# First filter layer and zero matmuls while x loads, and a query latent computed with stationary weights, in an eight-core encoder layer

**Trace summary.** How to read it: one execution, slowest core, us unless ns; L and a number is a source line. 1 busy time by engine, 2 the same in 40 slices (tenths; PEclk the granted TensorE clock), 3 DMA queues, 4 the chain that set the end, 5 groups by cost and what they waited for, 6 DMA issues and landing times. The chain is left out here.

```text
span 501.2 us, 7350 instructions; the slowest of 8 cores (497.8 to 501.2 us)
## 1 busy us (share of the span) xinstructions
PE 476.6 (95%) x2906; PEld 404.3 (81%) x2906; DVE 336.5 (67%) x407; ACT 265.5 (53%) x452; POOL 111.2 (22%) x79
## 2 busy tenths in 40 slices
PE   0999999999999999999979999999999999999996
PEld 0688687888899955545445899999999999999995
DVE  2470588836344338899985566665999987676765
ACT  3595643422224489888765022253666666555553
POOL 0000130000000144879794410031322222000000
PEclk9998999999999999999998999988999999999998
DMA  8989711202042200000002910309786897878701
GB/s 211 320 289 270 207 43 43 95 1 84 1 119 92 90 1 0 1 1 1 1 0 72 314 49 2 127 1 287 261 271 214 268 298 260 254 255 264 242 29 52
DMA packets 19270, 67.53 MB, mean 135 GB/s; under 512 B 2594, under 2 KB 3587, under 8 KB 18980
## 3 DMA queue, kind: packets, MB, share of 16 engines
q1 hardware_dynamic: 19236, 67.06, 42.7%
HBM read 66.40 MB, written 0.66 MB: 134 GB/s over the span
## 5 line engine op out<-in xcount | busy, mean ns | idle before, releaser
L1480 DVE TENSOR_TENSOR wsl<-ring,wsh 128x1024 fp32r<-128x1024 f32 x69 | 90.8, 1337 | 22.8 <-ACT wsh L1244 22.5
L1244 ACT ACTIVATE wsh<-ring 128x1024 fp32r<-128x1024 f32 x69 | 72.8, 1058 | 37.3 <-PE ps L919 37.3
L918 PE MATMUL ps<-xwp,wsh 128*128 128x320 f32 x256 | 66.4, 347 | 0.0
L918 PE MATMUL ps<-hidp,wsh 128*128 128x320 f32 x256 | 66.1, 346 | 0.0
L564 PE MATMUL ps<-XH,wh 128*128 128x512 f32 (+1 forms) x192 | 51.6, 378 | 12.3 <-ACT wh L1076 11.5
L919 PE MATMUL ps<-xwp,wsl 128*128 128x160 f32 x256 | 60.4, 236 | 0.0
L919 PE MATMUL ps<-hidp,wsl 128*128 128x160 f32 x256 | 60.4, 236 | 0.0
L1405 POOL TENSOR_TENSOR Y<-Y,prod 128x512 f32<-128x512 f32 (+1 forms) x30 | 48.8, 1639 | 18.4 <-DVE prod L1480 16.9
L564 PEld LDWEIGHTS ps<-XH,wh 128*128 128x128 f32 x192 | 33.1, 196 | 21.2 <-issue 15.1
L564 PE MATMUL ps<-XL,wh 128*128 128x512 f32 (+1 forms) x192 | 49.4, 367 | 0.0
L564 PE MATMUL ps<-XH,wl 128*128 128x512 f32 (+1 forms) x192 | 48.9, 364 | 0.0
(11 more groups left out here) (243 smaller groups left out, 954.1 us busy)
## 6 DMA issues: line engine op xcount, KB each, us to landing
ring<-ring SPq DMA_DIRECT2D x81, 512.0 KB, 5.4
xraw<-xT SPq DMA_DIRECT2D x8, 640.0 KB, 12.1
xtok<-xtok SPq DMA_DIRECT2D x10, 512.0 KB, 6.8
ring<-wz SPq DMA_DIRECT2D x8, 512.0 KB, 9.3
early<-ring SPq DMA_DIRECT2D x3, 512.0 KB, 5.8
wql<-wql SPq DMA_DIRECT2D x1, 1024.0 KB, 5.8
plew<-plew SPq DMA_DIRECT2D x1, 1024.0 KB, 13.6
fmask<-mask SPq DMA_DIRECT2D x2, 384.0 KB, 11.7
```

The costliest lines, as they stand in the source:

```text
L918: mm(out, cols(wsh[i % SPLIT], k, P), moving, start=k0 + k == 0, stop=k0 + k == last)
L1244: fn(wsh[i % SPLIT][:, :], raw_tile(r)[:, :], ACT.Copy).then_inc(ws_hi, 1)
L1480: return V_.tensor_tensor(out, a, b, op)
```

**Starting point.**

- median of 3 runs: 502.78 us (502.51 to 503.73)
- the profiled execution's own time: 502.97 us
- span of its slowest core (7): 501.2 us, so 1.77 us lie outside the span
- spans of cores 0 to 7: 497.8, 500.7, 500.7, 498.5, 499.7, 500.9, 500.4, 501.2 us
- busy share of the span, core 7: PE 95%, PEld 81%, DVE 67%, ACT 53%, POOL 22%
- TensorE's first matmul, core 7: 11.52 us after the span's start
- DMA rate in the first 60 us, core 7: 207 to 320 GB/s; nearly idle from 60 to 240 us

**Computes.**

```python
xn = rmsnorm(x); proj = xn @ w_in                 # 3*512 | 256 | 128 | 32 columns
hy, q_lat, kv_lat, k_rope = split(proj)
# implicit filters of the long convolution
h = sin(freq * (z @ filt_w1 + filt_b1))           # z: 33 features of a lag
h = sin(freq * (h @ filt_w2 + filt_b2))
h = (h @ filt_w3) * decay                         # -> FFT convolution with hy
# latent attention
q = (rmsnorm(q_lat, q_a_norm_w) @ w_q_b)          # then a per-head norm, rotary, softmax attention
x = x + concat(rmsnorm(y_hy), rmsnorm(y_mla)) @ w_out
x = x + square(relu(rmsnorm(x) @ w_mlp1)) @ w_mlp2
x = x + sigmoid(x @ w_ple_gate) * rmsnorm(p @ w_ple_proj)
```

**Change tried.**

1. SP loads `feat` and `fw1` first, ahead of `prm` and the first row of x; `fw2` moves behind row 2 and gets a semaphore of its own.
2. TensorE no longer does the filter's first layer inside `shared_first`. It runs three matmuls of a zero tile `warm` (128 x 320, float32), then the three of the filter's first layer, then six more zero matmuls, and then `shared_first` without asides. GpSimd zeroes `warm` at the very start. ACT takes the three `filter_turns(0, n)` ahead of the first row of x.
3. `query_latent` keeps 128 columns of `wql` stationary and moves the core's 160 tokens, so that its result comes out transposed. ACT squares it from PSUM (`qlsq`) and writes `qlT` at once. The row sums become four matmuls against a column of ones (`query_latent_sums`, at the place of the transposes); DVE multiplies the sums by 1/rms squared, POOL takes the power, DVE multiplies by 1/rms, and that factor is applied where ACT evicts the query projection (`query_squares`).
4. On DVE, `gate_sides` moves to the end of n = 0 and the query latent's small steps to the end of n = 1. On POOL, the two powers move behind the first one of the key norm.

```diff
+            load(feat[:, :], A["feat"], filt_in)
+            load(fw1[:, :], A["fw1"], filt_in)
             load(prm[:, :], A["prm"], prm_in)
             rows(0)
...
-            load(feat[:, :], A["feat"], filt_in)
-            load(fw1[:, :], A["fw1"], filt_in)
-            load(fw2[:, :], A["fw2"], filt_in)
             rows(2)
+            load(fw2[:, :], A["fw2"], filt2_in)
...
+            def warm_up(count):
+                pe.wait_ge(const_ready, 2)
+                for n in range(count):
+                    mm(bank(5, 2 * KVR), warm[:, 0:P], warm[:, :], start=True, stop=True)
...
-            shared_first({0: lambda: (filter_layer(0, 0), filter_layer(0, 1)), 1: lambda: filter_layer(0, 2)})
+            warm_up(3)
+            for n in range(3):
+                filter_layer(0, n)
+            warm_up(6)
+            shared_first({})
...
-                for s, (a, n) in enumerate(((0, OP), (OP, OS))):
+                for m in range(2):
                     for k in range(KD):
-                        ins = mm(bank(6 + s, QL)[0:n, :], cols(xow, k, XO)[:, a:a + n], cols(wql, k, QL),
-                                 start=k == 0, stop=k == KD - 1)
-                    ins.then_inc(ql_mm, 1)
+                        ins = mm(cols(bank(6), m, TO), wql[:, k * QL + m * P:k * QL + m * P + P], cols(xow, k, XO)[:, 0:TO],
+                                 start=m == 0 and k == 0, stop=k == KD - 1, skip_group_check=True)
+                ins.then_inc(ql_mm, 1)
...
-                    pe.wait_ge(ql_ev, 1)
+                    pe.wait_ge(ql_sq, 1)
+                    pe.wait_ge(qlt_ev, 2)
...
+                act.wait_ge(ql_mm, 1)
+                fn(qlsq[:, :], bank(6, 2 * TO), ACT.Square).then_inc(ql_sq, 1)
                 for k in range(2):
-                    fn(cols(qlT, k, TO), cols(bank(3), k, TO), ACT.Identity, scale=par("q_a", k)).then_inc(qlt_ev, 1)
+                    fn(cols(qlT, k, TO), cols(bank(6), k, TO), ACT.Identity, scale=par("q_a", k)).then_inc(qlt_ev, 1)
...
+                ts(qss[0:n, s:s + 1], bank(7)[0:n, s:s + 1], r, r, ALU.mult, ALU.mult).then_inc(q_red, 1)
...
                 dve.wait_ge(ql_pow, s + 1)
-                q = cols(qlat, s, QL)[0:n, :]
-                V_.tensor_scalar(q, q, qr[0:n, s:s + 1], None, ALU.mult).then_inc(ql_norm, 1)
+                tt(q, q, rxot[0:n, s:s + 1], ALU.mult).then_inc(ql_norm, 1)
```

More of the change, by code:

```diff
@@ L334, in build @@
                              "ysq_done", "sum_mm", "mix_ready")]
-        ql_mm, ql_ev, ql_sq, ql_ms, ql_pow, ql_norm, qlt_mm, qlt_ev, qp_mm, q_ev, q_sq, q_red, q_step, qf_done, qtr_mm, qt_ev = [
-            sem(n) for n in ("ql_mm", "ql_ev", "ql_sq", "ql_ms", "ql_pow", "ql_norm", "qlt_mm", "qlt_ev", "qp_mm", "q_ev",
+        ql_mm, ql_sq, ql_ms, ql_pow, ql_norm, qlt_mm, qlt_ev, qp_mm, q_ev, q_sq, q_red, q_step, qf_done, qtr_mm, qt_ev = [
+            sem(n) for n in ("ql_mm", "ql_sq", "ql_ms", "ql_pow", "ql_norm", "qlt_mm", "qlt_ev", "qp_mm", "q_ev",
                              "q_sq", "q_red", "q_step", "qf_done", "qtr_mm", "qt_ev")]
@@ L521, in filter_layer @@
                 if layer == 0:
-                    pe.wait_ge(filt_in, 48)
+                    pe.wait_ge(filt_in, 32)
                     if n == 2:
@@ L525, in filter_layer @@
                 else:
+                    pe.wait_ge(filt2_in, 16)
                     pe.wait_ge(filt_sin, 1)
@@ L687, in turn_keys @@
                     else:
-                        pe.wait_ge(ql_ev, 2)
+                        pe.wait_ge(ql_ms, 2)
                 for h in range(4):
@@ L739, in inverse, with query_latent_sums @@
                         ins.then_inc(inv_mm, 1)
-            def turn_query_latent():
-                pe.wait_ge(ql_norm, 2)
+            def query_latent_sums():
+                pe.wait_ge(ql_sq, 1)
                 for s, (a, n) in enumerate(((0, OP), (OP, OS))):
                     for k in range(2):
-                        ins = nc.tensor.transpose(bank(3)[:, k * TO + a:k * TO + a + n],
-                                                  qlat[0:n, s * QL + k * P:s * QL + k * P + P], ident[0:n, 0:n])
+                        ins = mm(bank(7)[0:n, s:s + 1], qlsq[:, k * TO + a:k * TO + a + n], ones[:, 0:1],
+                                 start=s == 0 and k == 0, stop=k == 1, skip_group_check=True)
                 ins.then_inc(qlt_mm, 1)
@@ L998, in _ @@
                 if n == 1:
-                    turn_query_latent()
+                    query_latent_sums()
                 if seg_at(n) is not None:
@@ L1210, in query_squares @@
                 act.wait_ge(qp_mm, s + 1)
-                fn(qf[s][0:n, :], ps[0:n, 5 * BANK:5 * BANK + NH * QK], ACT.Copy).then_inc(q_ev, 1)
+                act.wait_ge(ql_norm, s + 1)
+                fn(qf[s][0:n, :], ps[0:n, 5 * BANK:5 * BANK + NH * QK], ACT.Identity, scale=qr[0:n, s:s + 1]).then_inc(q_ev, 1)
                 if s:
-                    act.wait_ge(q_red, s)
+                    act.wait_ge(q_red, s + 2)
                 act.wait_ge(q_ev, s + 1)
@@ L1249, in _ @@
             act.wait_ge(prm_in, 16)
+            filter_turns(0, 0)
+            filter_turns(0, 1)
+            filter_turns(0, 2)
             x_high(0)
@@ L1435, in _ @@
             pool.wait_ge(ring_used, R_X0 + CT)
-            pool.wait_ge(ql_mm, 2)
+            pool.wait_ge(ql_mm, 1)
             for v in (VP, VS):
@@ L1440, in _ @@
                 G.memset(Y[part][:, :], 0.0).then_inc(v_ones, 1)
-            for s, n in enumerate((OP, OS)):
-                pool.wait_ge(ql_ms, s + 1)
-                power(qr[0:n, s:s + 1], qms[0:n, s:s + 1], half[0:n, 0:1], ql_pow)
             for n in range(NB + 1):
@@ L1447, in _ @@
                     power(cols(rk, n - 1, NH), cols(kss, n - 1, NH), half[:, 0:NH], rk_ready)
+                if n == 1:
+                    for s, rows in enumerate((OP, OS)):
+                        pool.wait_ge(ql_ms, s + 1)
+                        power(qr[0:rows, s:s + 1], qms[0:rows, s:s + 1], half[0:rows, 0:1], ql_pow)
                 if n - 1 in QUERIES_AT:
@@ L1697, in query_latent, with query_scale @@
                 n = (OP, OS)[s]
-                dve.wait_ge(ql_sq, s + 1)
+                dve.wait_ge(qlt_mm, 1)
+                r = rxot[0:n, s:s + 1]
+                ts(qss[0:n, s:s + 1], bank(7)[0:n, s:s + 1], r, r, ALU.mult, ALU.mult).then_inc(q_red, 1)
+                dve.wait_ge(q_red, s + 1)
                 mean_eps(qms[0:n, s:s + 1], qss[0:n, s:s + 1], QL).then_inc(ql_ms, 1)
+            def query_scale(s):
+                n = (OP, OS)[s]
+                q = qr[0:n, s:s + 1]
                 dve.wait_ge(ql_pow, s + 1)
-                q = cols(qlat, s, QL)[0:n, :]
-                V_.tensor_scalar(q, q, qr[0:n, s:s + 1], None, ALU.mult).then_inc(ql_norm, 1)
+                tt(q, q, rxot[0:n, s:s + 1], ALU.mult).then_inc(ql_norm, 1)
             def query_sums(s):
@@ L1760, in _ @@
                 if n == 0:
+                    gate_sides()
+                if n == 1:
                     query_latent(0)
                     query_latent(1)
-                if n == 1:
-                    gate_sides()
+                    query_scale(0)
+                    query_scale(1)
             def gated():
```

24 lines of the change are left out of this document (5 added, 19 removed).

**Outcome.** The kernel now needs 1.1% less time.

The changed kernel takes **497.22 us** (median of 4 runs, 495.92 to 499.04) against 502.74 beside it (4 runs), a ratio of 0.9889 with an interval of 0.9854 to 0.9924: faster by 5.5 us. The forecast was 499.1, its range 496.7 to 501.3. Medians and ratios in what follows leave out disturbed runs. The profiled run took 496.72 us, 1.8 of them outside its span.

The account below looks back on a forecast made before the run. TensorE, busy 95% of the span, was taken as the bound. Slowest core 5: 500.9 - 1.5 (start) - 1.9 (query latent) = 497.5, or 499.3 profiled; median 0.2 lower: 499.1 us, range 496.7 to 501.3.

Parts of the forecast that it names:

- k = 1 waits for row 1: Start: k = 2 begins 5.9 us after row 1 of x lands; gains 1.5 to 3.1 us by core.
- the shift of row 1: Start: loading feat and fw1 first delays rows 0 and 1 of x by 0 to 2.5 us, taken as 1.1.
- The asides cost 3.1 us: Start: filter matmuls inside the first products cost 1.85 us after k = 0 and 1.2 after k = 1.
- half rate is waited off: Start: of up to 2.6 us from full-rate first products, nearly all is lost waiting at k = 1.
- The zero matmuls end near 11.7, products at 0.85 us from the first: Start: zeros and filter passes finish before x arrives, so first XH·wh products run full rate, 0.85 instead of 1.40 us.
- a first product after 14 us: Start: listed sign that the prediction was wrong; first product was expected near 12 to 13 us.
- Query latent 1.9 us: Query latent: matmuls take 4.5 instead of 7.19 us; after waiting for brow and paying for the sums, 1.9 us gained.
- The 0.3 us for the sums: Query latent: four one-column matmuls, taken as 0.9 us, replace transposes of 0.62 us; 0.3 us lost on the path.
- DVE's wait for POOL is covered: End of n = 1: moved wait delays no TensorE filter block; exposed-wait rival 0.08, 500.8 us, some 1.7 us lost.
- The limiter comes sooner: Rival, chance 0.09: granted clock 0.81 from 33 to 47 us starts 4 us earlier, costing 0.75 us: 499.9.
- Core 5 owes 1 us of that to a half-rate stretch: Attention scores: 1 us of core 5's span is a half-rate stretch that may fall otherwise next time.
- the forecast's two mechanisms: Earlier start of k = 2, 1.5 to 3.1 us by core, and shorter query latent, 1.9 us.

Follow-up runs that it names:

- e11: Changed kernel without zero matmuls, features still loaded first, filter's first layer again as asides after k = 0 and k = 1: 499.45 us, ratio 0.9945.
- e3: Changed kernel without its nine zero matmuls: 497.50 us, ratio 0.9918.
- e8: Changed kernel without zero matmuls, with three filler matmuls in TensorE's waits at n = 10 and 11: 498.14 us, ratio 0.9908.
- e4: The kernel before, run again with no edit: 502.67 us.
- e5: The changed kernel, run again with no edit: 498.07 us, ratio 0.9916.
- e6: Changed kernel with three filler matmuls, results unused, in TensorE's waits for the keys at n = 10 and 11: 497.97 us, ratio 0.9911.
- e7: The kernel before with three filler matmuls, results unused, in TensorE's waits at n = 10 and 11: 502.25 us, ratio 0.9994.
- e1: The kernel before with only the query latent's edits, old start kept: 498.42 us, ratio 0.9919.
- e2: Changed kernel with the old query latent, so the new start alone: 500.32 us, ratio 0.9957.
- e12: Changed kernel with RX evicted sooner on ACT, fillers at n = 10 and 11, three sample-score heads inside the last spectrum: 499.92 us, ratio 0.9946.

**Why the forecast held, and where its steps did not.**

- **k = 1 waits for row 1.** Right on cores 3 to 7, and there the best step of the prediction: 21.07 us against 21.1 on core 7. On core 5 the step held but the number missed, 21.69 against 20.8. The term that was off is the shift of row 1, taken as 1.1 us throughout: on core 5 ACT takes row 1 at 15.65 us instead of 13.83, 1.8 later. On cores 0 to 2 the step failed. Core 1's 21.86 lies near the 22.3 foretold by luck: its row 1 came only 0.1 us later, at 15.34, and with 5.9 us k = 2 would have started at 21.2, but the late first product held it.
- **The asides cost 3.1 us, half rate is waited off.** e11 against e3 and e8 gives 2.1 to 2.8 us for the asides. The zeros shorten k = 0 by some 2 us and bring k = 2 forward by 0.1 to 0.9, and no time that the runs can tell: "worth little by itself" held.
- **The zero matmuls end near 11.7, products at 0.85 us from the first.** Only nearly. On core 7 the second batch took 5.17 us, not 3.4, since the granted clock was 0.50 from 8 to 11 us, behind the filter's matmuls with 33 x 64 weights; 12.47 us for the first product was still in time. On cores 0 to 2 the filter's six passes took 5.4 us, not 2.8, at half rate throughout, and the first product came at 14.6 to 15.1. The prediction had named a first product after 14 us as a sign of being wrong, and on these three cores it was. Core 0, which it did not work out, lost 0.4 us by it: k = 2 starts at 22.20 instead of 21.77, where row 1, 3.3 us later than before (15.79 against 12.46), and 5.9 us would give 21.7.
- **Query latent 1.9 us.** 4.51 us for the 4.5 foretold, then 0.43 us of waiting for `brow`, as written. The stage gave 2.18. The 0.3 us for the sums were not lost: the piece behind them is 101.3 us in both kernels, on cores without the half-rate stretch.
- **DVE's wait for POOL is covered.** Right: `qr` holds DVE for 0.31 and 0.35 us, and no `filter_block` waits for it.
- **The limiter comes sooner (0.09).** This rival failed outright, and in sign: it took the 0.81 for a property of the products that could only move. The sum did so too, since it kept the 0.81 in every core's span. It was there in one profile, of the kernel before, and in none of the thirteen others. The Trainium skill ("TensorE: Matmul & The Clock Gate", Part 1) has the current limit come once three cores of a die run dense matmuls, and hold while the load lasts. This case doesn't agree: the same products on eight cores ran at 1.00 in e4, and where 0.81 came, it ended amid them. Its cost on core 7, 1.64 + 2.58 us, is in the 6.3 us of the profiles; e4 and e5 show that it isn't needed for the change's gain.
- **"Core 5 owes 1 us of that to a half-rate stretch".** The term was mis-sized: it is 1.6 or 3.3 us, on some core in nearly every profile. It took back 3.2 us on core 7.
- **Left out:** the chain token rows, rms, `xdiag`, `RX`. TensorE, earlier now, waits there up to 3.5 us on single cores where token rows come late (e5); on core 3 of the changed kernel the piece from k = 2 to `own_gate` took 139.4 us instead of 138.3.

So of the 6.3 us between the two profiles' slowest core, 5.3 are the forecast's two mechanisms on that core, 4.2 the lost 0.81, and 3.2 were given back. That the total lies in the range is in part luck. The forecast hung on core 5, 497.5 us, and core 5 came out at 492.3: of its 8.6 us only 2.8 are the two mechanisms (3.4 foretold), 4.2 are the lost 0.81 and 1.7 the half-rate stretch that it did not draw this time. Core 7, which drew the long one, brought the slowest span back to 494.9.

Against kernels before without 0.81 the slowest core gains 4.2 (e5) and 4.3 us (e6 against e7); the intervals of these and of the 5.5 first measured overlap. The mean span of the eight cores, over the runs that the medians rest on, hangs less on what one core draws and is known to 0.2 to 0.4 us (two standard errors):

| beside each other | mean span of the cores, us |
|---|---|
| before; e1 (query latent); e2 (start); e3 (both, no zeros) | 497.94; 495.08; 495.94; 494.21 |
| before; e5 (both) | 498.00; 494.74 |
| e7 (before, filled); e6 (both, filled) | 498.06; 494.46 |

By this measure the whole change is worth 3.3 to 3.7 us, about the 3.7 that the forecast took off the slowest core, and each part gains by itself: the query latent 2.9, the start 2.0. Together they give less than the sum. The late waits of e5 and the draws in the scores are candidates for the rest, but no run separates them.

**What to carry to other kernels.**

Cut every core's span at the same few starts before you believe a total: pieces that agree to 0.1 us between cores and runs separate a gain from a clock that changed elsewhere. Moving small work into the time before the data comes pays for what it takes off the path; raising the clock in that time paid nothing here, as on five cores data was what TensorE waited for next and on three the zero matmuls themselves held the first product up. And when TensorE comes earlier, look for the next chain that was just in time.

**What was not expected.**

- The granted clock fell in time in which TensorE was busy: behind the filter's 33 x 64 matmuls (0.64 from 7.2 to 11.9 us on core 7, where its last wait, ended at 6.73, had been 0.28 us), and it rose again under the zero matmuls; and in the scores with 96 x 128 weights and 32 or 128 moving columns.
- The half-rate stretch in the scores costs one of two amounts, 1.6 or 3.3 us, and nothing between them, in all profiles but e12's.
- The kernel before took the same 502.7 us for different reasons: in one profile with the clock at 0.81 for some 15 us early and again late (core 7), in another at the full clock there, with 3.3 us lost in the scores.
